# A two-block network on one core: the norms between the products reordered, split by halves, and partly made on GpSimd

### What is the reference?

```python
# block 1
proj = h @ w_in                                   # then SSD and gated linear attention
mix  = (sigmoid(gate_ssd) * (y @ w_ssd_branch) + sigmoid(gate_gla) * (o @ w_gla_branch)) @ w_out
x = layer_norm(ALPHA * x + mix, ln1_g, ln1_b)
x = layer_norm(ALPHA * x + square(relu(x @ w_up)) @ w_down, ln2_g, ln2_b)
# block 2, for each of two layers
h = rms_norm(x, g_pre)
proj = h @ w_in_2                                 # then three kinds of attention
x = x + rms_norm(concat([o_a, o_b, o_c]) @ w_out_2, g_post)
```

### What does the change do?

- The order of the chunks changes: the third and fourth quarter of t = 0 come before those of t = 1. All eight pieces of the product behind an edge are worked through by halves, in two groups of four.
- At the two layer norms GpSimd makes the chunks of the fourth quarter (5 and 7), with three operations each, where VectorE used two.
- VectorE's list at an edge is written anew for the three kinds: the sums of the second half are taken earlier, the gains of the RMS norm are multiplied between other steps, and the interleaving points move.
- The squares on ScalarE come one block later before the RMS norms; at n = 2 a turned chunk is copied out between them.
- The input for the first sum is loaded by columns in four parts, the layer norm's weights by a function of their own. The result is sent by SyncE instead of ScalarE, in the order in which its chunks are made.
- At the start the first chunks of the input are completed before the first weight is converted, and 14 multiplications of zeros follow the first turns. The lower turns (`LOWER_FIRST`) start three pieces later.

```diff
+LOWER_FIRST = 5
-WARM = 8
+WARM, WARM_ON = 8, 14
-CHUNKS = ((0, 0), (1, 0), (0, 1), (1, 1), (2, 0), (2, 1), (3, 0), (3, 1))
+CHUNKS = ((0, 0), (1, 0), (0, 1), (1, 1), (2, 0), (3, 0), (2, 1), (3, 1))
+BY_POOL = (5, 7)
+RESULT = (0, 1, 4, 5, 2, 3, 6, 7)
...
-        for q in range(HALVED):
-            b.halved[q] = ("begin", n)
-        for m, at in enumerate(((0, 0), (3, 0), (0, 1), (2, 1), (3, 1), (4, None), (5, None))):
+        for q in range(2 * HALVED):
+            b.halved[q] = ("begin", n, q // HALVED)
+        for m, at in enumerate(((0, 0), (2, 0), (0, 1), (1, 1), (3, 1), (5, 0), (7, 0))):
...
 # TensorE, the start
             turn_input(0)
+            zeros(WARM_ON)
...
 # ScalarE and VectorE, the start
             for k in range(8):
-                if k % 2 == 0:
+                if k >= 2 and k % 2 == 0:
                     convert(k // 2)
...
+                if k == 1:
+                    convert(0)
...
 # TensorE, ScalarE and VectorE, the lower turns
-                    yield 2 + 3 * n + t
+                    yield LOWER_FIRST + 3 * n + t
...
 # ScalarE, an edge
             if n >= 2:
-                squares(0)
+                squares(0, NB - 2)
+                squares(0, NB - 1)
             one_over_root(0)
             if n < 3:
                 take(0)
             if n >= 2:
-                squares(1)
+                squares(1, NB - 2)
+            if n < 3:
+                take(1)
+            if n >= 2:
+                squares(1, NB - 1)
             one_over_root(1)
...
-            take(1)
             take(2)
             take(3)
             yield 1
             take(4)
+            yield 2
             take(5)
-            yield 2
+            yield 4
             take(6)
+            if n:
+                send(0, 5)
+            yield 5
             take(7)
...
 # VectorE, an edge
+            def into_layer():
+
+                taken(ends[0], 0)
+                statistics(0)
+                mean(0)
+                chunk(0)
+                chunk(1)
+                taken(ends[0], 1)
+                low(0)
+                statistics(1)
+                mean(1)
+                low(1)
+
+            def between_layers():
+
+                third, fourth = ends
+                gain(NB - 3, 0)
+                taken(third, 0)
+                taken(fourth, 0)
+                gain(NB - 3, 1)
+                mean(0)
+                gain(NB - 2, 0)
+                chunk(0)
+                chunk(1)
+                taken(third, 1)
+                low(0)
+                taken(fourth, 1)
+                low(1)
+                gain(NB - 1, 0)
+                mean(1)
+                gain(NB - 2, 1)
+
+            def at_the_end():
+
+                third, fourth = ends
+                gain(NB - 3, 0)
+                gain(NB - 3, 1)
+                taken(third, 0)
+                taken(fourth, 0)
+                gain(NB - 2, 0)
+                mean(0)
+                gain(NB - 1, 0)
+                taken(third, 1)
+                chunk(0)
+                gain(NB - 2, 1)
+                chunk(1)
+                chunk(4)
+                taken(fourth, 1)
+                chunk(5)
+                mean(1)
+                gain(NB - 1, 1)
+                for m in (2, 3, 6, 7):
+                    chunk(m)
...
-            low(0)
-            sums(1)
-            low(1)
             chunk(2)
             chunk(3)
             low(2)
             chunk(4)
+            yield 1
             low(3)
-            yield 1
             chunk(5)
             low(4)
-            low(5)
+            if n == 2:
+                gain(NB - 1, 1)
             yield 2
             chunk(6)
+            low(5)
+            yield 4
             chunk(7)
             low(6)
-            yield 3
+            yield 5
             low(7)
...
 # GpSimd
+        def some_chunks(n):
+
+            pool.wait_ge(*load[1]["ln", n])
+            for m in BY_POOL:
+                c, t = CHUNKS[m]
+                cols = slice(c * BLK, (c + 1) * BLK)
+                some = total[:, t, cols]
+                pool.wait_ge(*edge.act["root", n, t])
+                pool.tensor_scalar(some, some, mean_var[:, t, 0:1], mean_var[:, t, 1:2], ALU.subtract,
+                                   ALU.mult).then_inc(*edge.pool("centred", n, m))
+                pool.wait_ge(*edge.pool.now)
+                pool.tensor_tensor(some, some, ln_g[:, cols], ALU.mult).then_inc(*edge.pool("scaled", n, m))
+                pool.wait_ge(*edge.pool.now)
+                pool.tensor_tensor(some, some, ln_b[:, cols], ALU.add).then_inc(*edge.pool("y", n, m))
...
 # SyncE, the result
+        for m in RESULT:
+            c, t = CHUNKS[m]
+            cols = slice(c * BLK, (c + 1) * BLK)
+            sp.wait_ge(*edge.dve["y", 1 + LAYERS, m])
+            sp.dma_start(rows(out[0])[:, t, cols], total[:, t, cols]).then_inc(*result_out(m))
```

More of the change, by code:

```diff
@@ L305, in schedule @@
         b = block(weight_at(i["w_out"][0], j * BLK, BLK), KT, KT, BLK, "sum", ("mix",), j, True)
+        if j == 0:
+            beside(b, "norm_weights", 0, at=2)
     edge_of(0, [b])
@@ L314, in schedule @@
                 beside(b, "sum_begins", 1, at=12)
+                beside(b, "norm_weights", 1, at=16)
         for j in range(NB):
@@ L440, in emit @@
     gate_in = tally("gate_in", 16)
+    total_in = tally("total_in", 16)
     columns_in = tally("columns_in", 16)
@@ L449, in emit @@
     out_done = tally("out_done", 16)
+    result_out = tally("result_out", 16)
     start = stage("start")
@@ L457, in emit @@
     total_up = stage("total", "act dve")
-    edge = stage("edge")
+    edge = stage("edge", "pe act dve pool")
     tail = tally("tail")
@@ L462, in emit, with chunk_made @@
     post = stage("post", "act dve")
+    def chunk_made(n, m):
+        return (edge.pool if n < 2 and m in BY_POOL else edge.dve)["y", n, m]
     def both_landed(b):
@@ L627, in at_start, with zeros @@
         def at_start():
+            def zeros(n):
+                for _ in range(n):
+                    pe.matmul(bank[7][:, 0:P], drained[:, 1, 0, 0:P], drained[:, 1, 0, 0:P], start=True, stop=True)
             pe.wait_ge(*start.dve["zeros"])
-            for _ in range(WARM):
-                pe.matmul(bank[7][:, 0:P], drained[:, 1, 0, 0:P], drained[:, 1, 0, 0:P], start=True, stop=True)
+            zeros(WARM)
             turn_input(0)
+            zeros(WARM_ON)
             yield
@@ L930, in factor_ready @@
                 pe.wait_ge(*start.dve["lo", q + 1])
-            begins = b.halved.get(0, ("", 0))
+            begins = b.halved.get(0, ("", 0, 0))
             if begins[0] == "begin" and q % 2 == 0:
@@ L1289, in sum_begins @@
                 act.wait_ge(*merge.pe["o_turned", 7])
-                for t in range(NT):
-                    act.dma_start(total[:, t, :], rows(i["x"][0])[:, t, :]).then_inc(*load[1]("total"))
+                for c in range(NB):
                     yield
-                    yield
-                rows_of = ("ln1_g", "ln1_b")
+                    cols = slice(c * BLK, (c + 1) * BLK)
+                    act.dma_start(total[:, :, cols], rows(i["x"][0])[:, :, cols]).then_inc(*total_in("total"))
+                yield
+                yield
+                act.wait_ge(*total_in["total"])
             else:
                 act.wait_ge(*edge.pe["turned", 0, 7])
-                act.wait_ge(*edge.dve["y", 0, 7])
+                act.wait_ge(*chunk_made(0, 7))
                 act.wait_ge(*edge.dve["lo", 0, 7])
[L1299 to L1308, removed]
             for t in range(NT):
@@ L1311, in sum_begins, with norm_weights, squares @@
                 A(total[:, t, :], total[:, t, :], ACT.Copy, scale=ALPHA).then_inc(*total_up.act("scaled", n, t))
-        def edge_stage(n):
[L1315 to L1321, removed]
+        def norm_weights(n):
+            if n == 0:
+                act.wait_ge(*merge.pe["o_turned", 7])
+                act.wait_ge(*drain_dve[start_of["ssd_branch", NB - 1].number])
+            else:
+                act.wait_ge(*chunk_made(0, 7))
+            for to, name in ((ln_g, ("ln1_g", "ln2_g")[n]), (ln_b, ("ln1_b", "ln2_b")[n])):
+                act.dma_start(to, row_of(i[name][0], D)).then_inc(*load[1]("ln", n))
+                yield
+                yield
+        def edge_stage(n):
+            def squares(t, j):
+                act.wait_ge(*edge.dve["sum", n, j, t])
+                act.wait_ge(*post.act.now)
+                A(junk[:, t * BLK:(t + 1) * BLK], total[:, t, j * BLK:(j + 1) * BLK], ACT.Square,
+                  accum_out=sq2[:, t, j:j + 1]).then_inc(*post.act("square", n - 2, j, t))
             def take(m):
@@ L1341, in send @@
             def send(t, chunk):
-                act.wait_ge(*edge.dve["y", n, chunk])
+                act.wait_ge(*chunk_made(n, chunk))
                 act.dma_start(rows(out[0])[:, t, :], total[:, t, :]).then_inc(*out_done(n - 1, t))
```

(65 more changed lines are left out.)

17 lines of the change are left out of this document (8 added, 9 removed).

### What does the profiler show before the change?

How to read it: one execution, slowest core, us unless ns; L and a number is a source line. 1 busy time by engine, 2 the same in 40 slices (tenths; PEclk the granted TensorE clock), 3 DMA queues, 4 the chain that set the end, 5 groups by cost and what they waited for, 6 DMA issues and landing times.

```text
span 2951.7 us, 34802 instructions
## 1 busy us (share of the span) xinstructions
PE 2896.1 (98%) x13580; PEld 2403.7 (81%) x13580; DVE 1773.6 (60%) x2275; ACT 1486.1 (50%) x2061; POOL 81.8 (3%) x126
## 2 busy tenths in 40 slices
PE   9999999999999999999999999999899999899998
PEld 7888888888888788787888888888788888688887
DVE  5566666666655565566655555555666646566546
ACT  5456666666545564443443434434455445545544
POOL 0000000000000000000000000000000010000010
PEclk9999999999999999999999999999999999999999
DMA  7756766666766667864665655656476676576675
GB/s 235 255 180 236 235 229 224 231 227 227 254 228 234 213 230 240 291 223 135 229 201 177 200 172 197 202 164 213 142 256 209 206 222 227 170 227 216 218 219 168
DMA packets 329443, 632.07 MB, mean 214 GB/s; under 512 B 27741, under 2 KB 47005, under 8 KB 327998
## 3 DMA queue, kind: packets, MB, share of 16 engines
q1 hardware_dynamic: 269824, 508.23, 53.3%
q10 hardware_dynamic: 46702, 77.46, 8.0%
q0 software_dynamic: 12752, 44.15, 4.3%
HBM read 580.06 MB, written 49.69 MB: 213 GB/s over the span
## 4 chain that ended last, share of the span: by engine, by line
PE 92%; DVE 3%; DMA 2%; ACT 2%; issue 1%; ACTq 0%; DVEq 0%; SPq 0%
PE bank L981 28%; PE bank L983 28%; PE bank L982 28%; PE bank L614 2%; DVE w_lo L1637 1%; PE bank L835 1%; DMA raw<-in_w_gla_branch 1%; PE bank L851 1%; PE bank L708 1%; DMA raw<-in_w_in 1%; ACT w_hi L1013 1%; PE bank L843 0%; PE bank L824 0%; ACT arena L1334 0%; PE bank L682 0%
## 5 line engine op out<-in xcount | busy, mean ns | idle before, releaser
L1637 DVE TENSOR_TENSOR w_lo<-raw,w_hi 128x1024 fp32r<-128x1024 f32 (+1 forms) x980 | 1158.9, 1206 | 701.7 <-ACT w_hi L1013 689.8
L981 PE MATMUL bank<-w_lo,x_hi 128*128 128x512 f32 (+2 forms) x3888 | 1534.4, 395 | 19.7 <-DVE x_lo L1949 9.7
L983 PE MATMUL bank<-w_hi,x_lo 128*128 128x512 f32 (+2 forms) x3888 | 1513.0, 389 | 0.0
L982 PE MATMUL bank<-w_hi,x_hi 128*128 128x512 f32 (+2 forms) x3888 | 1511.9, 389 | 0.0
L1013 ACT ACTIVATE w_hi<-raw 128x1024 fp32r<-128x1024 f32 (+1 forms) x980 | 993.9, 1044 | 699.8 <-PE bank L983 253.4
L981 PEld LDWEIGHTS bank<-w_lo,x_hi 128*128 128x128 f32 x3888 | 733.2, 189 | 173.5 <-DVE x_lo L1949 11.9
L983 PEld LDWEIGHTS bank<-w_hi,x_lo 128*128 128x128 f32 x3888 | 732.9, 188 | 151.7
L982 PEld LDWEIGHTS bank<-w_hi,x_hi 128*128 128x128 f32 x3888 | 733.6, 189 | 147.2 <-issue 2.9
L1018 ACT ACTIVATE x_hi<-bank 128x512 fp32r<-128x512 f32 (+1 forms) x104 | 57.2, 588 | 291.9 <-PE bank L614 291.9
L1642 DVE TENSOR_TENSOR x_lo<-bank,x_hi 128x512 fp32r<-128x512 f32 (+1 forms) x104 | 67.0, 676 | 165.5 <-ACT x_hi L1018 165.5
L2293 POOL DMA_DIRECT2D proj<-stage x60 | 43.0, 717 | 2586.8 <-DVE stage L2168 1652.6
(11 more groups left out here) (219 smaller groups left out, 1282.7 us busy)
## 6 DMA issues: line engine op xcount, KB each, us to landing
raw<-in_w_in SPq DMA_DIRECT2D x496, 512.0 KB, 5.0
raw<-in_w_up SPq DMA_DIRECT2D x128, 512.0 KB, 4.0
raw<-in_w_down SPq DMA_DIRECT2D x128, 512.0 KB, 4.5
raw<-in_w_out SPq DMA_DIRECT2D x96, 512.0 KB, 4.8
raw<-in_w_ssd_branch SPq DMA_DIRECT2D x64, 512.0 KB, 5.6
proj<-stage POOLq DMA_DIRECT2D x60, 512.0 KB, 5.6
arena<-proj ACTq DMA_DIRECT2D x50, 512.0 KB, 4.8
raw<-in_w_gla_branch SPq DMA_DIRECT2D x32, 512.0 KB, 5.5
```

The lines of the kernel that those rows point to most:

```text
L981: pe.matmul(o, x_hi[:, xk, tokens(t)], w_lo[:, r, k, 0:b.n], start=a, stop=False)
L982: pe.matmul(o, x_hi[:, xk, tokens(t)], w_hi[:, r, k, 0:b.n], start=False, stop=False)
L983: op = pe.matmul(o, x_lo[:, xk, tokens(t)], w_hi[:, r, k, 0:b.n], start=False, stop=z_)
L1637: TT(w_lo[:, p % SPLIT_RING, 0:b.per, 0:b.n], raw[:, p % RAW_RING, 0:b.per, 0:b.n], w_hi[:, p % SPLIT_RING, 0:b.per, 0:b.n].bitcast(F32), ...
```

### How long did it take before?

| | us |
|---|---|
| median of 3 runs | 2962.7 (2957.05 to 2965.86) |
| the profiled execution | 2953.14 |
| its span in the trace | 2951.7 |
| PE busy in the span | 2896.1 (98%) |
| VectorE / ScalarE / GpSimd busy | 1773.6 (60%) / 1486.1 (50%) / 81.8 (3%) |
| granted TensorE clock, mean | 0.993 |

### Did it help?

New time over old: 0.9876, so faster.

The changed kernel takes 2922.8 us, median of 4 runs (2922.0 to 2924.3), against 2959.9 us of the kernel before in the same comparison (2954.4 to 2966): 37 us less, ratio 0.9876, 95% interval 0.986 to 0.9893. The forecast was 2945 us, with a range of 2936 to 2956. The direction was right; the gain was twice as large.

The account below looks back on a forecast made before the run. The prediction took TensorE to bound the kernel; gains of 6 + 5 + 5 + 1 + 2 + 1 = 20 us, less 2 for new waits, gave 2962.7 - 18, about 2945 us, range 2936 to 2956.

Parts of the forecast that it names:

- The kernel is bound by TensorE: Whole kernel: TensorE idles only 55.6 us of the 2951.7 us span, so the change can gain only part of that.
- The layer norms' chunks come in time: Layer norms: TensorE's 7.3 us of chunk waits nearly go, as VectorE loses the fourth quarter and halves come later; 6 us.
- Of the waits for the RMS norm's chunks: RMS norms: of 6.9 us, the second wait, about 3.5 us, goes and the first shortens by about 1.5; 5 us.
- Of the waits for low parts: Between the halves: waits of 9.7 us, from ScalarE's and VectorE's order, fall by half, counted as 5 us.
- The start, 1 us: Start: input's low part no longer waits behind the weight's 1.23 us conversion, but zeros occupy TensorE about as long; 1 us.
- The lower turns, 2 us: Lower turns: the wait of 2.1 us for a reloaded head goes with the later turns; counted as 2 us.
- the end, 1.3 us: End: third quarter's sum and gains come earlier, so the last four chunks start about 1.3 us sooner; 1 in the sum.
- 2 us off for new waits: Whole kernel: 2 us taken off the summed gain, since finer halves need every chunk in its turn.
- The sum taken off the median: Whole kernel: the gain of 18 us was subtracted from 2962.7 us, giving about 2945 us.
- The other side: Two layer norms: late GpSimd quarters or slowed VectorE cost some 5 us or more per half, about 2975 us; slower 0.05.

### Why was the prediction right in its direction and half in size?

The kernel became 37 us faster (2959.9 to 2922.8); the forecast was 18. The kernels measured form a chain from before to after, each step one part of the change (medians; the kernels beside which they ran differ by up to 1.7 us):

| kernel | us | step |
|---|---|---|
| before | 2961.0 | |
| + start, lower turns, loads | 2948.6 | -12.4 |
| + new lists of VectorE and ScalarE but for one place, loads of the second layer norm, new end | 2929.3 | -19.3 |
| + that place: the seventh chunk ahead of the low part of the sixth | 2921.3 | -8.0 |
| + the order by halves | 2923.0 | +1.7 |
| + GpSimd's share: the changed kernel | 2922.8 | -0.2 |

**The main cause** is the order of work in the lists of VectorE and ScalarE at the norms: 27.3 us with the end, of which the trace puts 2.6 at the end. Work that TensorE wanted next stood in these lists behind work that waited for TensorE's own last turn. One such place is shown by itself: with only the seventh chunk moved ahead of the low part of the sixth, the kernel before fell by 10.7 us to 2948.7; put back in the kernel with the new lists and the old order it cost 8.0 us, and in the changed kernel 4.9. Another is read from the trace and was not tried by itself. VectorE at the norm between the two layers, in the kernel before:

```profile
2546.89 1.22 DVE L1637 TENSOR_TENSOR w_lo<-raw,w_hi 128x1024 fp32r<-128x1024 f32 x1 [5.02 <-ACT w_hi L1013]
2548.03 0.68 DVE L1949 TENSOR_TENSOR x_lo<-arena,x_hi 128x512 fp32r<-128x512 f32 x1
```

and ScalarE:

```profile
2545.28 0.63 ACT L1338 ACTIVATE x_hi<-arena 128x512 fp32r<-128x512 f32 x1
...
2545.82 1.99 ACT L1013 ACTIVATE w_hi<-raw 128x1024 fp32r<-128x1024 f32 x2
```

The high part of the last chunk was done at 2545.9; its low part started at 2548.03, behind the conversion of a weight for which VectorE had waited 5.02 us, and TensorE waited 1.96 us for it, with 8 matmuls at half clock after that. How the other 16.7 us divide among their parts (sums and roots of the second half earlier, gains between, later squares, other points of interleaving) was not measured.

The steps that failed: the sum left out the half clock behind the waits (7.8 us by the traces) and the waits at the product with `w_gla_branch` (4.4 us), it took the waits of a fast execution for those of the median (likely about 6 us), and it credited GpSimd and the order by halves with what the lists did. The waits that it did count at the norms fell about as forecast: 16 us were counted, and 23.9 us fell by 14.8, to 9.1.

Step by step:

- *The kernel is bound by TensorE, so only its idle time can be gained.* Mostly right: idle time fell by 25.8 us, from 55.6 to 29.8. The other 5.2 us of the span's 31 came off its busy time, as fewer matmuls ran at half clock; the added zeros put 3.3 us onto it.
- *The layer norms' chunks come in time because GpSimd takes the fourth quarter and the halves want it later: 6 us.* The size was near (these waits fell from 7.3 to 2.5 us), the cause wrong. Without GpSimd's share the kernel takes 2923.0 us, with the old order as well 2921.3. With the seventh chunk alone moved ahead in VectorE's list these waits fell to 3.4 us in the kernel before.
- *Of the waits for the RMS norm's chunks, 6.9 us, 5 go.* They fell by 2.5, to 4.4. Both old waits did about as forecast: the first went from 3.43 to 2.24 us, and that for the seventh chunk, 3.46 us, went. But a new one of 2.19 us came at the third turn, which the new order puts 12 matmuls behind the second turn instead of 18; with the old order and the new lists it is 0.21. TensorE at the third and the seventh turn in the changed kernel:

```profile
2502.08 0.66 PE L626 MATMUL bank<-ident,arena 128*128 128x128 f32 x4 [2.19 <-DVE arena L1975]
...
2516.92 0.60 PE L626 MATMUL bank<-ident,arena 128*128 128x128 f32 x4
```

- *Of the waits for low parts, 9.7 us, half goes.* They fell to 2.2, by 7.5.
- *No charge for the clock.* This was a step left out. In the kernel before seven waits had a stretch at the lower of the two clock levels behind it, 60 matmuls in all that started 0.427 us apart instead of 0.227; in the changed kernel it is 21 in three stretches. 39 x 0.2 = 7.8 us of the 31. With TensorE kept busy in three of those waits, by 12 multiplications of the identity in each, the granted clock stayed at 1.00 there instead of 0.77 and 0.83, though nothing came earlier. The Trainium skill, page TensorE: Matmul & The Clock Gate, section "What's actually happening", states that a lack of activity halves TensorE's clock and that activity restores it; the filled waits agree. The 7.8 us are a sum over two traces and not what full clock alone is worth: with the waits filled the norms became 9.1 us shorter, and 7.6 of these were lost again at later waits.
- *The start, 1 us: the zeros last about as long as the old wait.* It gave 2.5 by the trace. The first product started 0.6 us earlier, and the first 9 matmuls ran at full clock, not at half.
- *The loads of the first sum's input and of the first layer norm's weights, not counted.* The stretch with `w_gla_branch` gave 6.4 us by the trace. TensorE's wait for the merged rows there stood in the list of waits of the kernel before, but not among those that were added up. The traces show the loads to be part of its cause: alone in the kernel before they gained 2.6 us at that product, put back into the changed kernel they cost 2.9 there. By the medians they gave 6.8 us in the kernel before (2953.7 against 2960.5) and cost 0.4 put back, so what they are worth in the whole kernel stays open. The wait in the kernel before (us in total, times, longest us):

```profile
PE bank L614 <- DVE arena L2211: 4.4, 2, 2.5
```

- *The lower turns, 2 us, and the end, 1.3 us,* gave 1.4 and 2.6 by the trace. At the end the last four chunks start 0.8 us sooner behind the last product, where 1.3 were forecast; the other 1.8 us lie between these chunks and the end of the span, where the result is sent, and were not counted.
- *2 us off for new waits.* New waits did appear behind the second norm, 1.70 us with 7 matmuls at half clock at a turn at 2133 us; the stretch from there to the next norm gave back 5.2 of the 9.0 us gained at the norm. The 2 us taken off were too few.
- *The sum taken off the median.* This step failed too. The waits were read in an execution of 2953.1 us, the fastest of the kernel before, and taken from its median of 2962.7. Between its runs a longer span goes with a lower granted clock, 2953.2 us at 0.994 and 2963.8 at 0.991 (0.003 of 2955 us is 8.9 us of work lost). The median execution thus likely had more to lose than the trace showed, which was not traced: 31 us by the traces, 37 by the medians. The changed kernel's runs lie within 2.3 us.
- *The other side: GpSimd's quarters late, or VectorE slowed beside them, some 5 us or more at each half and about 2975 us.* They were not late. A chunk took 5.6 to 6.4 us there against 1.5 on VectorE and slowed single operations of VectorE, one from 0.69 to 1.75 us. That one reached TensorE: it waited 2.06 us for a low part at the second layer norm, and 0.99 with VectorE making all chunks. In the median it does not show (2922.8 and 2923.0).

### What carries over to other kernels?

When TensorE waits for an engine that works a list in order, look at what that engine did just before: if it idled for a result of TensorE's own last step and then made something whose inputs were long there, move that ahead; here two moved lines gave 10.7 us, more than another engine and a new order of products together. Charge a wait of TensorE with the slow matmuls behind it as well as its own length, look whether the next wait takes the gain back, and count every wait of the list that the change touches, its loads too. If the runs of a kernel lie further apart than the gain in question, see where in them the profiled execution stands before taking its waits for those of the median.

### What did the runs show of the hardware that was not expected?

- Which wait drops the clock is not told by its length alone: the kernel before had no half clock behind a wait of 3.43 us at 2510.9, but 8 matmuls at half clock soon behind one of 1.93 us at 2117.2, after 4 that had still run at full clock. With the wait of 4.25 us ahead of that one filled by multiplications of the identity, a wait of 1.94 us at the same place had none behind it. With the same program, the mean granted clock differs from execution to execution (0.989 to 0.994 in the kernel before).
- GpSimd took 2.07 to 2.70 us for a two-step operation on 128x512 float32 values with a scalar per row, and 1.26 to 1.76 us for one with two tensors.
